# The middle of a two-block transformer's second block as one program, its mixer steps placed between the halves of its projections

## The diff under test

The input projection, the mixer and the output projection become one block. A list of moments, one for each of its 52 halves and three pauses, is walked by TensorE, VectorE and ScalarE; after a moment's half each engine runs the mixer steps that are due. Low parts are all made by VectorE. The attention groups become six: one of all four heads over the 128 keys that the first query block can see, two of two heads over 256, for each kind of attention. ScalarE takes the copies out of PSUM. The output projection goes by chunks of the mixed row instead of by output columns, in the order in which the chunks are ready.

```diff
+def second_pieces(I, l):
+
+    rows, tiles = second_weights(I, l)
+    row = lambda b: [(rows[b][j], ROW2[b][1]) for j in range(DC // 2)]
+    col = lambda order: [(tiles[j], 512) for j in order]
+    return row(0) + col(SecondMiddle.CF_TILES) + row(1) + col(SecondMiddle.SC_TILES)
...
+    AHEAD = 2
+    PAUSES = {48: 3}
+    CF_TILES, SC_TILES = (8, 9, 6, 7), (2, 3, 4, 5, 0, 1)
+    OUT_ORDER = (2, 3, 6, 7, 0, 1, 4, 5)
+    MIX_JOB = {2: 0, 3: 0, 6: 1, 7: 1, 0: 2, 1: 2, 4: 3, 5: 3}
+    MW, SW = ROW2[0][1], ROW2[1][1]
+    TAPS = {17: 2, 18: 2, 19: 2, 20: 2, 21: 2}
...
+        row = lambda b: [("row", b, c) for c in range(DC)]
+        col = lambda n, count: [("col", n + i, h) for i in range(count) for h in range(2)]
+        self.plan = row(0) + col(0, 4) + row(1) + col(4, 6)
+        self.n_in = len(self.plan)
...
+    def moments(self):
+
+        for k in range(self.nh):
+            for _ in range(self.PAUSES.get(k, 0)):
+                yield None
+            yield k
...
+    def vector(self, dve):
+        K = self.K
+        side = Beside(self.vector_steps(dve))
+        self.entry.vector(dve)
+        for v, k in enumerate(self.moments()):
+            if k is not None and EARLY <= k + self.AHEAD < self.nh:
+                K.split_lo(dve, self.k0h + k + self.AHEAD, self.widths[k + self.AHEAD])
+            side.at(v)
+        side.rest()
...
+        for v, k in enumerate(self.moments()):
+            if k is not None and k < self.n_in:
+                kind, i, part = self.plan[k]
+                if kind == "row":
+                    if i == 0:
+                        self.entry.chunk_ready(pe, part)
+                    w = self.widths[k]
+                    K.row_half(pe, k0 + k, part, [self.row_banks(i)[:, t, 0:w] for t in range(TT)], w)
+                else:
+                    if i >= 2 and part == 0:
+                        pe.wait_ge(self.col_free, i - 1)
+                    K.col_half(pe, k0 + k, self.col_bank(i))
+            elif k is not None:
+                i, h = divmod(k - self.n_in, 2)
+                c = self.OUT_ORDER[i]
+                if i == 0 and h == 0:
+                    pe.wait_ge(self.row_free, 4)
+                    pe.wait_ge(self.col_free, 10)
+                if h == 0:
+                    pe.wait_ge(S["lo"], self.MIX_JOB[c] + 1)
+                K.out_half(pe, k0 + k, *self.out_parts(c), acc, h, start=(i == 0), stop=(i == DC - 1))
+            side.at(v)
+        side.rest()
...
+    def units(self, g):
+
+        if g % 3 == 0:
+            return [(0, h) for h in range(4)], P
+        return [(1, 2 * (g % 3 - 1) + u) for u in range(2)], SEQ
...
+        def scores(g, bank):
+
+            units, w = self.units(g)
+            for u, (t, h) in enumerate(units):
+                q, k = (mT[:, h, :], mT[:, MH + h, :]) if g < 3 else (sT[:, h, :], sT[:, SH + h // 2, :])
+                ins = T.matmul(self.s_bank(bank)[:, u * w:(u + 1) * w], q[:, t * P:(t + 1) * P], k[:, 0:w], start=True, stop=True)
+            ins.then_inc(S["scored"], 1)
...
+        def turned(g):
+
+            act.wait_ge(S["p_turned"], g + 1)
+            if g >= 2:
+                act.wait_ge(S["pv"], g - 1)
+            A.activation(self.pt[:, g % 2].rearrange("p c n -> p (c n)"), self.t_bank, ACT.Copy).then_inc(S["p_out"], 1)
...
+        yield 42
+        mix_job(2)
+        yield 43
+        pe.wait_ge(S["tapped"], CF_K + 1)
+        turn_convs(2)
+        yield 49
+        mix_job(3)
...
+    def take_taps(self, dve, count):
+
+        for s in range(self.taken, min(self.taken + count, CF_K)):
+            dve.wait_ge(self.S["tapped"], s + 1)
+            self.tapped(2, s)
+            self.tapped(3, s).then_inc(self.S["tapped"], 1)
+            self.taken += 1
...
+            if g < 3:
+                scale = M_QK ** -0.5
+                bias = bcast_mid(self.causal[:, t, 0:w], n)
+            else:
+                scale = S_DIM ** -0.5
+                bias = self.window[:, t, units[0][1]:units[0][1] + n, 0:w]
+            V.scalar_tensor_tensor(by_unit(self.biased[:, g % 3]), by_unit(self.s_bank(bank)), scale, bias,
+                                   MUL, SUM).then_inc(S["biased"], 1)
...
+            if v == 43:
+                mix_lo(2)
+            if v == 44:
+                dve.wait_ge(S["conv_turned"], 2)
                 for t in range(TT):
-                    for half, c0 in enumerate((256, 768)):
-                        r = sums[:, 4 * t + 2 * half:4 * t + 2 * half + 2, :].rearrange("p a b -> p (a b)")
-                        nc.vector.tensor_tensor(mix[:, t, c0:c0 + 256].rearrange("p (h w) -> p h w", h=4),
-                                                o[:, t, 256 * half:256 * half + 256].rearrange("p (h w) -> p h w", h=4),
-                                                bcast_last(r, 64), ALU.mult)
+                    ins = V.bn_stats(self.stats[:, t, :], O[:, t * 256:(t + 1) * 256])
+                link(ins)
+                for t in range(TT):
+                    ins = V.bn_aggr(self.moms[:, t, :], self.stats[:, t, :])
+                ins.then_inc(S["cf_var"], 1)
+            if v == 45:
+                dve.wait_ge(S["cf_std"], 1)
+                link(V.reciprocal(self.std[:], self.std[:]))
+                for t in range(TT):
+                    ins = V.scalar_tensor_tensor(self.cf[:, t], O[:, t * 256:(t + 1) * 256], self.moms[:, t, 0:1],
+                                                 gains[:, GA:GA + 256], DIFF, MUL)
+                link(ins)
+                for t in range(TT):
+                    ins = V.scalar_tensor_tensor(self.cf[:, t], self.cf[:, t], self.std[:, t:t + 1],
+                                                 gains[:, GA + 256:GA + 512], MUL, SUM)
+                ins.then_inc(S["cf"], 1)
+            if v == 47:
+                dve.wait_ge(S["silu"], 1)
+                squares(512)
+                add_up(3)
+            if v == 48:
+                normed(3, 512)
+            if v == 50:
+                mix_lo(3)
+            self.take_taps(dve, self.TAPS.get(v, 1) if v < 42 else CF_K if v == 42 else 0)
...
+            with ExitStack() as c1:
+                if l:
+                    ln2 = K.sb("ln2_rows", [P, 2 * D], F32, c1)
+                    entry = LayerNormEntry(K, c1, "ln2", ln2_gain, ln2_bias, K.right, by_token(K.left), ROW2[0][1])
+                else:
+                    ln2 = None
+                    entry = TurnEntry(K, "turn4", K.x, None, K.right, by_token(K.left), ROW2[0][1])
+                SecondMiddle(K, c1, l, taps, mix_gain, table, entry, ln2, first_pieces([], q_tiles)).run()
...
-                        project(K, "in2", in_blocks, rows, in_tiles, chans, entry, K.right, K.left[:, 0:2],
-                                first_pieces(out_blocks, None), (loads, 3 * 16), convs,
-                                (small, in_tiles.shape[0] + len(in_blocks) * DC // 2 - 1, biases), ln2_steps if l else None)
-                    K.close_banks()
-                    mixer_attention(K, rows, gains, table, mix, causal, window, w_uq, w_ukv, convs.step, (biases_in, 2 * 16))
-                    convs.finish(mix, gains[:, GA:GA + 256], gains[:, GA + 256:GA + 512])
...
-                project(K, "out2", out_blocks, None, None, None, TurnEntry(K, "turn5", mixn, mix_gain, K.left), K.right, None,
-                        first_pieces([], q_tiles))
...
+                project_columns(K, "peer_q", q_tiles, qT, entry, K.right[:, 0:2], ahead(u_src(0)), load_also, (keys_in, 16),
+                                ln1_steps)
```

More of the change, by code:

```diff
@@ L487, in project @@
     assert k0 % 2 == 0
[L488 to L494, removed]
+    used, free = K.sem("w_used"), K.sem(f"{name}_col_free")
+    nt = tiles.shape[0]
+    nh = 2 * nt
     AHEAD = 2
@@ L499, in _ @@
         def _(sp):
[L500 to L504, removed]
+            for q, (src, width) in enumerate([(tiles[j], 512) for j in range(nt)] + list(after)):
                 if q >= K.ahead:
                     K.load_piece(sp, k0 // 2 + q, src, width)
[L507 to L520, removed]
+                if q == SLOTS:
+                    load_also(sp)
+            sp.wait_ge(*loaded)
         @block.scalar
@@ L524, in _ @@
             entry.scalar(act)
[L525 to L537, removed]
+            for k in range(EARLY, nh):
+                K.split_hi(act, k0 + k)
         @block.vector
@@ L575, in _ @@
                 if j >= 2:
-                    pe.wait_ge(col_free, j - 1)
+                    pe.wait_ge(free, j - 1)
                 for h in range(2):
                     K.col_half(pe, k0 + 2 * j + h, col[:, j % 2, 0:SEQ], entry=entry if j == 0 else None)
[L579 to L588, removed]
     K.half += nh
@@ L1952, in scalar, with second_weights @@
         self.K.nc.scalar.activation(self.sc[:], self.r[:], ACT.Sin).then_inc(self.ready, 1)
-def layer_norm(K, name, src, dst, gain, bias, width):
-    nc = K.nc
-    step = min(width, 512)
-    n = width // step
```

(319 more changed lines are left out.)

701 lines of the change are left out of this document (258 added, 443 removed).

## The program it belongs to

```python
proj = x @ w_in                              # 1024 x 1696+512: conv, latent, conformer, window parts
o1 = gb * causal_depthwise_conv(gc * h, w3)  # 3 taps
o2 = mla_attention(...)                      # latent attention, 4 heads, causal, rope
o3 = silu(layer_norm(causal_depthwise_conv(a * sigmoid(gate), w31) + b))   # 31 taps
o4 = swa_sink_attention(...)                 # window of 128 keys, 4 heads, a sink each
mix = rms_norm_2(concat(o1, o2, o3, o4))     # by heads of 64
x = layer_norm(ALPHA * x + mix @ w_out)
q = x @ peer_w_q                             # the expert queries
```

## Where the time went without the edit

| | |
|---|---|
| median of 3 runs | 2945.5 us (2943.68 to 2945.87) |
| the profiled execution, its span | 2944.41 us, 2942.6 us |
| TensorE products (PE), weight loads (PEld) busy | 2712.1 us (92%), 2423.4 us (82%) |
| VectorE (DVE), ScalarE (ACT), GpSimd (POOL) busy | 2088.4 us (71%), 1481.8 us (50%), 220.9 us (8%) |
| low parts of weights on VectorE | 1432, 684 ns each |
| low parts of weights on GpSimd | 160, 1367 ns each |

### One profiled run, no edit

How to read it: one execution, slowest core, us unless ns; L and a number is a source line. 1 busy time by engine, 2 the same in 40 slices (tenths; PEclk the granted TensorE clock), 3 DMA queues, 4 the chain that set the end, 5 groups by cost and what they waited for, 6 DMA issues and landing times. The chain is left out here.

```text
span 2942.6 us, 57193 instructions
## 1 busy us (share of the span) xinstructions
PE 2712.1 (92%) x17384; PEld 2423.4 (82%) x17384; DVE 2088.4 (71%) x4674; ACT 1481.8 (50%) x2884; POOL 220.9 (8%) x168
## 2 busy tenths in 40 slices
PE   7989989989985899899999999976999899999997
PEld 6759988679874899899988888855999899988886
DVE  5757767567667658977767777676569777777776
ACT  5545555545432445456655555524454466555554
POOL 0000000000020034400000000200144100000000
PEclk9999999999985999999999999977999999999999
DMA  5225553246540557655567777612577555577775
GB/s 190 85 65 172 184 191 101 72 131 184 184 166 1 162 179 229 188 159 174 174 204 233 232 232 233 206 57 79 154 229 215 158 173 176 171 233 234 234 233 180
DMA packets 194020, 504.57 MB, mean 171 GB/s; under 512 B 22528, under 2 KB 88320, under 8 KB 192512
## 3 DMA queue, kind: packets, MB, share of 16 engines
q1 hardware_dynamic: 193920, 503.33, 55.2%
HBM read 468.64 MB, written 34.60 MB: 171 GB/s over the span
## 5 line engine op out<-in xcount | busy, mean ns | idle before, releaser
L182 DVE TENSOR_TENSOR w_lo<-w_raw,w_hi 128x512 fp32r<-128x512 f32 (+2 forms) x1432 | 973.3, 684 | 341.8 <-ACT w_hi L173 321.4
L173 ACT ACTIVATE w_hi<-w_raw 128x512 fp32r<-128x512 f32 (+2 forms) x1592 | 927.1, 621 | 267.4 <-PE banks_right L217 136.8
L215 PE MATMUL up_up<-hT_hi,w_hi 128*128 128x256 f32 x2048 | 594.4, 290 | 26.8 <-DVE w_lo L182 20.7
L217 PE MATMUL up_up<-hT_hi,w_lo 128*128 128x256 f32 x2048 | 581.6, 284 | 0.0
L216 PE MATMUL up_up<-hT_lo,w_hi 128*128 128x256 f32 x2048 | 581.1, 284 | 0.0
L215 PEld LDWEIGHTS up_up<-hT_hi,w_hi 128*128 128x128 f32 x2048 | 394.8, 193 | 31.2 <-DVE w_lo L182 24.0
L227 PE MATMUL banks_left<-w_hi,expert_hi 128*128 128x512 f32 x1024 | 407.6, 398 | 7.8 <-DVE w_lo L182 7.8
L228 PE MATMUL banks_left<-w_lo,expert_hi 128*128 128x512 f32 x1024 | 406.9, 397 | 0.0
L229 PE MATMUL banks_left<-w_hi,expert_lo 128*128 128x512 f32 x1024 | 406.9, 397 | 0.0
L216 PEld LDWEIGHTS up_up<-hT_lo,w_hi 128*128 128x128 f32 x2048 | 394.4, 193 | 0.0
L217 PEld LDWEIGHTS up_up<-hT_hi,w_lo 128*128 128x128 f32 x2048 | 393.7, 192 | 0.0
(11 more groups left out here) (366 smaller groups left out, 4162.3 us busy)
## 6 DMA issues: line engine op xcount, KB each, us to landing
w_raw<-in_peer_u_c SPq DMA_DIRECT2D x256, 512.0 KB, 3.6
w_raw<-in_peer_v SPq DMA_DIRECT2D x256, 512.0 KB, 3.6
w_raw<-in_w_up_c SPq DMA_DIRECT2D x88, 512.0 KB, 3.7
expert_gelu_held<-expert_gelu SPq DMA_DIRECT2D x256, 128.0 KB, 1.8
expert_back<-expert_gelu_held SPq DMA_DIRECT2D x256, 128.0 KB, 3.4
w_raw<-in_w_down SPq DMA_DIRECT2D x44, 512.0 KB, 4.3
w_raw<-in_w_in_r SPq DMA_DIRECT2D x40, 512.0 KB, 3.6
w_raw<-in_w_in_c SPq DMA_DIRECT2D x32, 512.0 KB, 3.7
```

What stands on the lines that cost most here:

```text
L173: self.nc.scalar.activation(self.w_hi[:, k % SLOTS, 0:width], self.raw_half(k, width), ACT.Copy).then_inc(self.sem("w_hi_done"), 1)
L182: self.nc.vector.tensor_tensor(self.w_lo[:, k % SLOTS, 0:width], self.raw_half(k, width), self.w_hi[:, k % SLOTS, 0:width].bitcast(F32), A ...
L215: self.nc.tensor.matmul(bank, hi, self.hT_hi[:, c, :], start=(c == 0), stop=False)
L217: last = self.nc.tensor.matmul(bank, lo, self.hT_hi[:, c, :], start=False, stop=(c == DC - 1))
```

## On the chip

The kernel now needs 2.9% less time.

| | before | after |
|---|---|---|
| median | 2945.68 us (2943.68 to 2949.04, 4 runs) | 2860.92 us (2857.84 to 2862.68, 4 runs) |
| ratio, 95% interval | | 0.971 (0.9695 to 0.9726) |
| span of the profiled execution | 2942.6 us | 2860.5 us |
| TensorE's weight loads, share of the span | 82% | 84% |

The kernel is 84.8 us faster. Both passes of the changed part gained alike. In the first pass the stretch from the first input product to the LayerNorm behind the output projection shrank from 169.2 us to 126.9 us, in the second from 171.0 (1874.7 to 2045.7) to 128.6 us (1833.7 to 1962.3). That is 42.3 and 42.4 us, 84.7 in all, as much as the medians differ. (The two profiled executions are 82.1 us apart, so outside these stretches the one after took 2.6 us more.)

What follows compares the result with a forecast made beforehand. The prediction took VectorE's own work, 105 us, plus 25 us for waits to bound a pass at 130 us instead of 169; some 39 us per pass, 78 us over two, gave 2868 us, range 2832 to 2908.

Steps and rivals of the forecast that it cites:

- the bound: From input projection to LayerNorm: VectorE's own work, 105 us, plus 25 us for waits, makes 130 us per pass.
- filling this stretch: Dense halves fill the 89 us where only the mixer runs; 130 us instead of 169, some 39 us per pass.
- 25 us for waits: Added to VectorE's 105 us per pass, for steps hanging on other engines and the last group of columns.
- the entry's: About 10 us of entry per pass, counted within the 105 us.
- The 11 us of low parts: Of 36 us for VectorE's 52 low parts per pass, about 11 us that GpSimd did before.
- The masked keys: In the mixer's attention they go, one reason VectorE's 33 us of attention, norms and rotation is less than before.
- The clock: TensorE's clock expected at 1.00 in the changed stretch, as in the kernel's first 150 us.
- The rival: VectorE paces TensorE so thinly that it stays at the lower clock: perhaps 200 us per pass, about 3007 us; slower 0.05.

## Looking back

### Why the outcome was forecast and the bound behind it was not

The main cause of the gain is the overlap: dense halves that run while the mixer's engines wait for each other. With the mixer steps put back into a stretch without dense halves, and nothing else undone, the kernel took 2917.4 us instead of 2860.9, so 56.5 of the 84.8 us are lost (58 when each kernel is set beside the kernel before that ran with it). In the trace such a pass is 27.2 us longer: TensorE is idle for 21.1 us more, and the same 606 products take 6.1 us more. Before the change the mixer alone lasted 89 us per pass, with TensorE's mean clock at 0.60.

- The forecast said that filling this stretch would bring some 39 us per pass and 78 in all, to 2868 us. It brought 42.3 and 42.4 us, to 2860.9 us. The direction, the place and the filling as the cause were right.
- The step that failed is the bound: "what remains is VectorE's own work", 105 us, plus 25 us for waits. In the first stretch VectorE was busy for 89.1 us of 126.9 and idle for 37.8. With 26 of 31 taps left out it had 18.9 us less to do, and the pass shrank by 5.2 us only. So VectorE's sum does not set the length. TensorE, busy for 106.5 us, and the waits between engines that work in order are what the trace shows in its place; no run varied TensorE's work alone. That 105 + 25 came near 127 is luck in part: the work was counted 16 us above what the first stretch held (some 5 us of it, the entry's and the first low parts', lie ahead of the stretch) and the waits 13 us below.
- The 11 us of low parts that VectorE took from GpSimd were a term of that sum. With GpSimd making every second one again the kernel took 2862.9 us, its interval overlapping that of the change, and VectorE was busy for only 2.1 us less, because taps and other steps took longer while GpSimd worked (two taps 1.89 us, beside 0.85). So the term was nearer 2 us than 11, and this run says nothing on the bound.
- The masked keys were counted as a small part of VectorE's work. With the work of the groups that leave them out done twice the kernel took 2877.0 us, 17.7 us of the gain gone, and 19.8 us where the mixer has no dense halves beside it. Both overstate those keys, as the doubling gives ScalarE 3.1 us more of exponentials where leaving the keys out had saved 0.9. The steps lie on a chain through TensorE, VectorE and ScalarE, and their pass grew by 6.5 us where the largest share of one engine was 4.3 us.
- With the overlap taken away and these groups doubled the kernel took 2938.0 us, 6.8 us under the kernel before. So these two edits together undo nearly all of the gain. How the 27 us that are not overlap divide between the masked keys, six groups instead of eight, the single block and ScalarE's copies stays open.
- The clock was forecast at 1.00 through the stretch, as in the kernel's first 150 us. It was 0.92, with 0.66 in the ten microseconds that hold the end of TensorE's longest wait, 5.8 us.
- The rival, a TensorE paced so thinly that it stays at the lower level and takes 200 us per pass, did not come. The clock's two levels are 1.2 and 2.4 GHz; the mean of 0.92 means the higher one for most of the stretch. The Trainium skill, page "TensorE: Matmul & The Clock Gate", section "Part 1: The HAM clock gate", says that the slow level is the default and activity releases it. The trace agrees: 0.60 while the mixer ran alone, 0.92 with dense halves among its steps.

### What to carry to other kernels

Where a stretch of small, dependent steps leaves the engines waiting for each other, put independent dense work between the steps; here that was worth 56 to 58 of 85 us, with the same amount of work. Before counting an engine's sum of work as the bound of such a mixture, ask what each engine's order makes it wait for: taking 19 us from the engine that was thought to be the limit moved the pass by 5 us, while 2 to 4 us more on each of three engines along a chain moved it by 6.5. Work on such a chain is worth cutting even when every engine has idle time. And a run that is meant to relieve an engine shows something only if it does relieve it: with 16 of its subtractions moved to GpSimd, VectorE was busy for 2 us less and not 11.

### What the runs showed of the hardware

A low part took GpSimd 1358 ns and VectorE 683 ns in the changed kernel's page, so GpSimd was slower by a factor of two; yet who made them changed the time by less than the intervals tell apart. A VectorE instruction that ran beside a GpSimd low part was slowed too: two taps took 1.89 us with GpSimd at work and 0.85 us right after, and in the kernel before, a tap of 249 columns beside GpSimd took 992 ns on average and one of 250 columns without it 476 ns.

ScalarE paid for changes of function close to the end of the pass. Timeline of the changed kernel:

```profile
922.11 1.28 ACT L2160 ACT_TABLE_LOAD   x1
...
924.89 1.28 ACT L2096 ACT_TABLE_LOAD   x1
```

In the first pass there are six of these between 824 and 925 us, 7.7 us of ScalarE's time, as many as in this stretch of the kernel before; the last two lie around the SiLU of the last chunks, ahead of the last four output halves. The Trainium skill, page "ScalarE: Activation LUTs", section "What ACT_TABLE_LOAD costs", gives about 1283 ns for one, and the trace agrees with 1.28 us. The same passage of the Trainium skill adds a drain of about 1380 ns for every switch to a different set of functions. Here the trace differs: the load at 824.31 us follows the end of ScalarE's instruction ahead of it by 0.02 us and the next one starts at 825.60, so this switch took 1.3 us in all. What these loads cost the pass was not measured by itself.
